# A hybrid RWKV-7 / short-convolution decoder step: V turned two chunks at a time, states in the other weight buffer

### What is the reference?

```python
def _rwkv7_time_mix(h, wkv0, shift0, mu, w_rkv, w0, w1, w2, a0, a1, a2, g1, g2,
                    k_k, k_a, r_k, ln_w, ln_b, w_o):
    ...
    def step(S, inp):
        r_t, d_t, k_t, v_t, kk_t, b_t = inp
        S = (S * d_t[..., None, :]
             + jnp.einsum('bhij,bhj->bhi', S, -kk_t)[..., None] * b_t[..., None, :]
             + v_t[..., :, None] * k_t[..., None, :])
        return S, jnp.einsum('bhij,bhj->bhi', S, r_t)
    ...
    mean = jnp.mean(y, axis=-1, keepdims=True)
    var = jnp.mean(jnp.square(y - mean), axis=-1, keepdims=True)
    yn = ((y - mean) * lax.rsqrt(var + GN_EPS)).reshape(bsz, t_len, D_MODEL)
    ...
    o = ((yn + bonus.reshape(bsz, t_len, D_MODEL)) * g.astype(f32)).astype(h.dtype)
    return o @ w_o, S_fin.astype(wkv0.dtype), h[:, -1].astype(shift0.dtype)

def _trunk(x, wkv_in, shift_in, conv_in, p):
    for i in range(DEPTH):
        x = x + 0.5 * _swiglu(_rmsnorm(x, ...), p['ffn_w_gu'][i, 0], p['ffn_w_down'][i, 0])
        hn = _rmsnorm(x, p['mix_norm'][i])
        ...   # i = 0: _rwkv7_time_mix, i = 1: _short_conv_mix
        x = x + out
        x = x + 0.5 * _swiglu(_rmsnorm(x, ...), p['ffn_w_gu'][i, 1], p['ffn_w_down'][i, 1])
```

### What does the change do?

The second half of the states goes to raw buffer 1, as soon as slot 15 has been split from it. The slots of w_o are loaded in the order 0, 2, 1, 3 (before: 0, 1, 3, 2); slot 1 comes after the last store of a state, and is split in quarters in the group norm, not ahead of the chain. Six turns of V replace eleven: the 64 columns of two chunks are turned together. ScalarE copies the whole for the later chunk, whose rows lie right, and then moves the lower rows to the upper half for the earlier one, in two copies. A fourth V tile lies in `w_hi` 1.

```diff
-        uv = [at(f"uv{i}", [P, PAIRS, HD], start=q + (0, 2048, 16384)[i]) for i in range(3)]
+        uv = [at(f"uv{i}", [P, PAIRS, HD], start=(q, q + 2048, q + 16384, raw_start + 12 * BIG * P)[i]) for i in range(4)]
...
-        s0s = [at(f"s0_{i}", [P, SPC, PAIRS, HD], start=(e_start, raw_start)[i]) for i in range(2)]
+        s0s = [at(f"s0_{i}", [P, SPC, PAIRS, HD], start=(e_start, raw_start + 4 * BIG * P)[i]) for i in range(2)]
... mix_sp
             load_states(0)
-            load_slot(sp, "wo", 1)
+            sp.wait_ge(lo_ready, MIXB + 18)
+            load_states(1)
             sp.wait_ge(inv_large, 2 * (C - 2) + 1)
             sp.dma_start(tt_dram[1:9].rearrange("c h s t -> (c h) (s t)"), gt[0][:, :]).then_inc(inv_stored[0], 16)
-            sp.wait_ge(lo_ready, MIXB + 19)
-            load_states(1)
-            load_slot(sp, "wo", 3)
+            load_slot(sp, "wo", 2)
             for i in range(2, CHUNKS):
...
             sp.wait_ge(seq_stored, 16 * SEQS)
-            load_slot(sp, "wo", 2)
+            load_slot(sp, "wo", 1)
+            load_slot(sp, "wo", 3)
...
+        TURNS = [(9, 10), (0,), (1, 2), (3, 4), (5, 6), (7, 8)]
+        TURN_OF = {c: n for n, cs in enumerate(TURNS) for c in cs}
+        TURN_AT = {0: 2, 3: 3, 5: 4, 7: 5}
... chain_pe (uv[c % 3] is uv[c % 4] everywhere)
-            def turn_v(i):
-                c = ORDER[i]
-                if i:
-                    pe.wait_ge(v_turned, i)
+            def turn_v(n):
+
+                c = TURNS[n][0]
+                if n:
+                    pe.wait_ge(v_turned, n)
...
-                            last = pe.matmul(PS[rows, 6, p * HD:p * HD + HD], vy[rows, p, (c - 1) * C:(c + 1) * C], eye,
+                            last = pe.matmul(PS[rows, 6, p * HD:p * HD + HD], vy[rows, p, c * C:(c + 2) * C], eye,
...
                 if i + 1 < CHUNKS:
-                    pe.wait_ge(v_turned, i + 2)
+                    pe.wait_ge(v_turned, TURN_OF[ORDER[i + 1]] + 1)
...
-                if i + 2 < CHUNKS:
-                    turn_v(i + 2)
+                if i in TURN_AT:
+                    turn_v(TURN_AT[i])
... mix_act, in the loop over p of the group norm
                 act.activation(tmp[6 + p % 2][:, :NY], PS[:, p % 4, :NY], ACT.Square).then_inc(yc_sq, 1)
+                if p >= 4:
+                    q = slice((p - 4) * 4 * P, (p - 3) * 4 * P)
+                    act.wait_ge(raw_full[1], 16 * ((MIXB + 17) // 2) + 16)
+                    act.activation(whi[1][:, q], raw[1][:, q], ACT.Copy).then_inc(wo_hi if p < 7 else hi_ready, 1)
... chain_act (take_v is called for 0 and 1 ahead of the chain, then if i in TURN_AT)
+            def take_v(n):
+                act.wait_ge(turn_done, n + 1)
                 src = PS[:, 6, :].rearrange("p (a b) -> p a b", b=HD)
+                for c in reversed(TURNS[n]):
+                    if 4 <= c < PCHUNKS:
+                        act.wait_ge(y_done, POS[c - 4] + 1)
+                    dst = uv[c % 4] if c < PCHUNKS else uvs[c - PCHUNKS]
+                    if c == TURNS[n][-1] and c:
+                        act.activation(dst[:, :, :], src, ACT.Copy)
+                        continue
                     for hh in range(2):
                         rows = slice(HD * hh + C, HD * hh + 2 * C)
+                        came = rows if c == 0 else slice(HD * hh, HD * hh + C)
+                        last = act.activation(dst[rows, :, :], src[came], ACT.Copy)
+                last.then_inc(v_turned, 1)
...
             take_gate(3)
-            split(17)
... mix_dve
+            def wo_low(q):
+                c = slice(q * 4 * P, (q + 1) * 4 * P)
+                dve.wait_ge(wo_hi, q + 1) if q < 3 else dve.wait_ge(hi_ready, MIXB + 17 + 1)
+                dve.tensor_tensor(wlo[1][:, c], raw[1][:, c], whi[1][:, c].bitcast(F32),
+                                  ALU.subtract).then_inc(wo_lo if q < 3 else lo_ready, 1)
+
             for p in range(PAIRS):
...
                 dve.tensor_tensor(ar[:, 1, p, YC:], PS[:, p % 4, :NY], gate[:, p, 14:], ALU.mult).then_inc(yc_ready, 1)
+                if p >= 5:
+                    wo_low(p - 5)
             link(dve, dve.memset(rstd[:, :NY], 0.0))
             dve.wait_ge(gn_root, 1)
             dve.reciprocal(rstd[0:HEADS, :NY], ms[0:HEADS, :NY]).then_inc(gn_inv, 1)
+            wo_low(3)
... chain_dve
             dve.memset(st[0][:], 0.0).then_inc(st_ready, 1)
-            split(17)
```

More of the change, by code:

```diff
@@ L1009, in build_program @@
         gn_used = sem("gn_used")
+        wo_hi = sem("wo_hi")
+        wo_lo = sem("wo_lo")
         def chain_pe(pe, gate_group):
@@ L1016, in uv_of @@
                 c = ORDER[i]
-                return uv[c % 3] if c < PCHUNKS else uvs[c - PCHUNKS]
-            def turn_v(i):
-                c = ORDER[i]
-                if i:
-                    pe.wait_ge(v_turned, i)
+                return uv[c % 4] if c < PCHUNKS else uvs[c - PCHUNKS]
+            def turn_v(n):
+                c = TURNS[n][0]
+                if n:
+                    pe.wait_ge(v_turned, n)
                 else:
@@ L1370, in chain_act @@
         def chain_act(act, take_gate, split):
-            def take_v(i):
-                c = ORDER[i]
-                act.wait_ge(turn_done, i + 1)
+            def take_v(n):
+                act.wait_ge(turn_done, n + 1)
                 src = PS[:, 6, :].rearrange("p (a b) -> p a b", b=HD)
-                if c == 0:
+                for c in reversed(TURNS[n]):
[5 more added lines that the diff above has]
+                        continue
                     for hh in range(2):
                         rows = slice(HD * hh + C, HD * hh + 2 * C)
[L1378 to L1384, removed]
+                        came = rows if c == 0 else slice(HD * hh, HD * hh + C)
+                        last = act.activation(dst[rows, :, :], src[came], ACT.Copy)
+                last.then_inc(v_turned, 1)
             def mask(k):
@@ L1413, in chain_act @@
                     act.wait_ge(u_done, 2 * i + g + 1)
-                    dst = uv[c % 3] if c < PCHUNKS else uvs[c - PCHUNKS]
+                    dst = uv[c % 4] if c < PCHUNKS else uvs[c - PCHUNKS]
                     act.activation(dst[HD:HD + C, 4 * g:4 * g + 4, :],
@@ L1417, in chain_act @@
                         .then_inc(uv_act, 1)
-                if i + 2 < CHUNKS:
-                    take_v(i + 2)
+                if i in TURN_AT:
+                    take_v(TURN_AT[i])
                 if 1 <= i <= SEQS:
```

### What does the profiler show before the change?

The page is one execution under the profiler, slowest core; times in us unless marked ns, Lnnn a source line. Parts: engine busy times, 40 slices in busy tenths (PEclk is TensorE's granted clock), DMA queues, the critical chain, the costliest instruction groups (busy, mean ns, idle before and its releaser), DMA issues.

```text
span 1426.7 us, 28494 instructions
## 1 busy us (share of the span) xinstructions
PE 1369.5 (96%) x11734; PEld 1335.0 (94%) x11734; DVE 856.3 (60%) x1298; ACT 580.6 (41%) x757; POOL 23.7 (2%) x38
## 2 busy tenths in 40 slices
PE   5999999698999998999999999999999999999997
PEld 5999999588899885999999999999999999999996
DVE  5555544677995576755555555555457866555543
ACT  6333333376543423533333343333333345333332
POOL 0000000302000000000000000000000000000000
PEclk9999999899998999999999999999999999999998
DMA  6433344332234111344434444443444444444342
GB/s 230 147 136 132 129 139 141 118 120 89 77 122 167 36 41 45 137 140 148 144 140 134 160 152 147 147 146 128 144 168 148 148 147 148 147 147 147 122 143 98
DMA packets 44221, 188.98 MB, mean 132 GB/s; under 512 B 15889, under 2 KB 17297, under 8 KB 28017
## 3 DMA queue, kind: packets, MB, share of 16 engines
q1 hardware_dynamic: 44144, 187.89, 38.4%
HBM read 182.65 MB, written 5.22 MB: 132 GB/s over the span
## 4 chain that ended last, share of the span: by engine, by line
PE 88%; DVE 6%; ACT 3%; issue 1%; POOL 1%; DMA 1%; SPq 0%; DVEq 0%; ACTq 0%
PE psum L342 49%; PE psum L374 22%; PE psum L512 4%; PE psum L867 2%; PE psum L822 2%; DVE w_lo L256 2%; ACT w_hi L251 1%; PE psum L1057 1%; PE psum L1126 1%; PE psum L957 1%; PE psum L1090 1%; PE psum L1075 1%; PE psum L941 1%; DVE gt L1476 1%; DVE outer L1469 1%
## 5 line engine op out<-in xcount | busy, mean ns | idle before, releaser
L256 DVE TENSOR_TENSOR w_lo<-w_raw,w_hi 128x2048 fp32r<-128x2048 f32 (+1 forms) x187 | 386.7, 2068 | 223.0 <-ACT w_hi L251 222.7
L342 PE MATMUL psum<-x_hi,w_hi 128*128 128x322 f32 (+2 forms) x1600 | 499.3, 312 | 16.7 <-DVE w_lo L256 16.7
L251 ACT ACTIVATE w_hi<-w_raw 128x2048 fp32r<-128x2048 f32 (+1 forms) x187 | 324.1, 1733 | 445.9 <-PE psum L342 227.2
L342 PE MATMUL psum<-x_hi,w_lo 128*128 128x322 f32 (+2 forms) x1600 | 500.4, 313 | 0.0
L342 PE MATMUL psum<-x_lo,w_hi 128*128 128x322 f32 (+2 forms) x1600 | 500.3, 313 | 0.0
L342 PEld LDWEIGHTS psum<-x_hi,w_hi 128*128 128x128 f32 x1600 | 303.7, 190 | 18.4 <-DVE w_lo L256 18.3
L342 PEld LDWEIGHTS psum<-x_hi,w_lo 128*128 128x128 f32 x1600 | 302.5, 189 | 0.0
L342 PEld LDWEIGHTS psum<-x_lo,w_hi 128*128 128x128 f32 x1600 | 301.5, 188 | 0.2
L374 PE MATMUL psum<-h_hi,w_lo 128*128 128x322 f32 (+2 forms) x704 | 219.8, 312 | 0.0
L374 PE MATMUL psum<-h_lo,w_hi 128*128 128x322 f32 (+2 forms) x704 | 219.2, 311 | 0.0
L374 PE MATMUL psum<-h_hi,w_hi 128*128 128x322 f32 (+2 forms) x704 | 218.8, 311 | 0.0
(11 more groups left out here) (228 smaller groups left out, 1408.7 us busy)
## 6 DMA issues: line engine op xcount, KB each, us to landing
w_raw<-in_gu SPq DMA_DIRECT2D x88, 1024.0 KB, 4.7
w_raw<-in_down SPq DMA_DIRECT2D x64, 704.0 KB, 4.1
w_raw<-in_mix SPq DMA_DIRECT2D x16, 1024.0 KB, 4.8
w_raw<-in_scin SPq DMA_DIRECT2D x12, 1024.0 KB, 4.7
w_raw<-in_wo SPq DMA_DIRECT2D x4, 1024.0 KB, 4.9
w_raw<-in_scout SPq DMA_DIRECT2D x4, 1024.0 KB, 4.9
s<-in_wkv SPq DMA_DIRECT2D x8, 256.0 KB, 3.3
out_wkvs<-s SPq DMA_DIRECT2D x8, 256.0 KB, 2.0
```

Of the source, the lines that this page charges most:

```text
L251: act.activation(whi[par][:, :tiles * P], raw[par][:, :tiles * P], ACT.Copy).then_inc(hi_ready, 1)
L256: dve.tensor_tensor(wlo[par][:, :n], raw[par][:, :n], whi[par][:, :n].bitcast(F32), ALU.subtract).then_inc(lo_ready, 1)
L342: last = pe.matmul(PS[:, banks[j], :n], w[:, (2 * k + j) * P:(2 * k + j + 1) * P], v[:, k, :n], start=(k == 0 and i == 0), stop=(k == KT - ...
```

### How long did it take before?

| what | value |
|---|---|
| median of 3 runs | 1426.49 us |
| the profiled execution: its time, its span | 1428.53 us, 1426.7 us |
| busy share of the span | PE 96%, DVE 60%, ACT 41%, POOL 2% |
| granted clock of TensorE, mean | 0.985 |
| turn of one chunk: matmuls, time on PE | 32, 1.08 us |
| seven chunks in a row, 470.65 to 527.18 us | 8.08 us each |
| ACT busy in 503 to 511 us, about one chunk | 2.72 us of 8.00 |
| ACT copy of one turn, 128x512 | 0.60 us |
| ACT copy of 32 partitions twice (chunk 0) | 1.19 us for both |
| split of w_o's second slot: ACT at 447.54, DVE at 449.48 | 1.91 us, 2.29 us |

### What did the forecast say?

The prediction took TensorE's work to bound the chunk chain. It summed 4.3 us for the turns and 1.8 us for the states' wait and clock, less 0.2 us for the quarters, to 5.9 us: 1420.6 us, range 1416.3 to 1422.6.

### Faster or slower?

The kernel needs nearly the same time, 0.17% less.

The changed kernel takes 1424.88 us, median of 20 executions (1422.12 to 1427.52), against 1426.53 us for the kernel before (20 executions, 1423.75 to 1429.14). The ratio is 0.9983, interval 0.9977 to 0.9989, so about 2.4 us faster (1.6 to 3.3). That is outside the forecast range of 1416.3 to 1422.6 and under half of the forecast gain of 5.9 us.

The account below looks back on a forecast made before the run.

Parts of the forecast that it names:

- In the chain TensorE is the bound, and each of five dropped turns gives back 0.85 us: Chunk chain: TensorE limits it, a turn is worth 0.75 to 0.92 us, five dropped turns take 4.3 us off the path.
- The wait for the states goes, and a small part runs at full clock: Ahead of the chain: the 1.30 us wait goes, the clock falls about as before; 1.3 to 2.3 us saved, 1.8 summed.
- The quarters of w_o in the group norm cost 0.2 us.: Group norm: quarters of the 1.91 us split, 0.48 us each, fit ScalarE's gaps; 0.2 us charged.
- the way to slower: Group norm: w_o's second slot lands late, holding ScalarE before a square on the path for over 8 us; 1430 us.
- the case in which the gap alone brings the clock down: Ahead of the chain: without the gap 7.01 us become about 3.9, some 0.8 saved behind; 1417 us, chance 0.25.

### Why was the prediction wrong?

The direction was right, the size was not: 5.9 us faster was forecast, and 2.4 us (1.6 to 3.3) was measured. The main cause is that the chunk chain is limited by how fast TensorE gets its instructions and not by how long it works, so that a good part of the TensorE time taken out of it comes back as waiting. In the trace of the kernel with only the turns changed TensorE worked 4.58 us less in the chain than in a trace with all eleven turns, and the chain was 2.04 us shorter.

Two fillers, idle products whose result nobody reads, were put into the five chain steps of the changed kernel that had lost their turn. With 5.6 us of products of 128x128 by 512 columns (the wide filler, 40 instructions) it took 1425.37 us, against 1424.88 and 1425.33 us without; with 5.1 us of products of 32x32 by 64 columns (the small filler, 640 instructions) it took 1435.43 us.

1. **"In the chain TensorE is the bound, and each of five dropped turns gives back 0.85 us" (4.3 us).** This is the step that failed. The price came from one step of the kernel before that had no turn, the last but one, 7.16 us against 7.91 and 8.08 us. In the changed kernel two of the new turnless steps took 6.58 and 7.05 us, but two took 7.66 and 8.04 us, with TensorE standing 0.70 and 0.92 us in the middle of a group, where no semaphore is waited for. With the turns changed and nothing else the kernel was 0.1 to 2.7 us faster (ratio 0.9990), not 4.3. That TensorE was busy for 7.9 of 8.1 us looked like a bound by work. It was not: the wide filler gave turnless steps as much work as the old turn (1.13 against 1.08 us), with 8 instructions in place of 64, and from the second such step on they took 7.6 to 7.7 us, not 8.08.

   Why the shortfall is as large as it is stays open. Six turns in place of eleven are 320 instructions fewer, and at the 16 to 17 ns that an added one cost with the small filler they would be worth 5 us or more. They were worth 2.7 us at most. Seven steps in a row took 8.08 us each on average in the trace of the kernel before, and the same seven 7.80 us in that with the states and w_o changed alone, which has the same TensorE instructions there. So the supply is not equally fast in every execution; why fewer instructions gave so little is not shown.

   The chain of waits of the kernel before already held the sign of this:

```profile
508.63 0.18 issue
508.82 0.33 PE psum L1090 x3
...
516.57 0.36 issue
516.93 0.48 PE psum L1090 x9
...
524.46 0.20 issue
524.65 0.62 PE psum L1090 x14
```

   Three steps in a row TensorE stands still inside `step_s`, with 3, then 9, then about 16 matmuls of it left. A stop that moves by 6 or 7 matmuls, 12 to 14 instructions, at every step does not belong to a place in the program, but to a fixed number of instructions somewhat shorter than the step. By the trace such a step has 525 instructions of TensorE: 257 matmuls, 257 weight loads and 11 waits. The page of the profile has the instruction queue at 57 packets and 0.93 MB before, and 56 and 0.92 MB after, 16 KB each. The Trainium skill, "Runtime: NRT & Kernel Launch", section "Instruction fetch mechanics", says that engines stream instructions in blocks of 16 KiB, 256 instructions, and that the cost of a block boundary is mostly hidden. The size agrees with the packets here, and with the stop: two blocks are 512 instructions, 13 fewer than a step. That it is hidden does not hold in this chain: by the fillers 256 instructions cost 4.0 to 4.3 us. In the traces of the whole chain 19 packets came in 74.77 us before, 18 in 71.71 us after, 18 in 71.95 us with the wide filler and 20 in 81.04 us with the small one, always one in 3.9 to 4.1 us.

2. **"The wait for the states goes, and a small part runs at full clock" (1.8 us).** The mechanism was read rightly: the clock did fall without the 1.3 us gap, in the middle of unbroken thin products. The Trainium skill, "TensorE: Matmul & The Clock Gate", Part 1, says that activity releases the throttle; where the 16-column products with the states ran, the trace with the states and w_o alone has TensorE busy 8.00 of 8.00 us at 0.50, so being busy by the profile's count did not release it. The size was wrong: this term was worth nothing that could be measured. With the states and w_o changed alone the kernel took the time of the kernel before (ratio 1.0000, 0.9991 to 1.0009). In its trace the low stretch began earlier and lasted into the chain, and the way from the first product with the states to step 1 took 18.2 us against 17.9 us with the wait; in the two traces of the changed kernel it took 17.1 and 18.5 us.

3. **"The quarters of w_o in the group norm cost 0.2 us."** They cost 0.24 us in both traces of the changed kernel (22.32 and 22.31 us from the first product of the group norm to the first with w_o, against 22.08 us), and 0.7 us with the states and w_o alone (22.78 us). One visible part is the reciprocal, 0.34 us behind the root because VectorE was in its quarter. The load of w_o's slot 1, feared as the way to slower, was in time: ScalarE's first quarter followed its square without a wait.

4. **Not forecast: a fall of the clock inside the chain.** In both traces of the changed kernel TensorE was busy only 2.48 of 3.40 us around one of the stops, and then ran at 0.50; the step took 9.04 us instead of 7.99. In the kernels with either half of the change alone it did not happen in the one trace that there is of each. What it costs on average stays open: over all executions the mean clock was 0.985 and 0.984 for the changed kernel, 0.985 for the kernel before and 0.986 with the wide filler, whose trace has no fall in the chain.

The number for the case in which the gap alone brings the clock down, 1417 us, was not met in any kernel: without the gap the clock fell all the same.

### What carries over to other kernels?

Where TensorE runs hundreds of small products in straight-line code, count its instructions as well as its busy time: in this chain an added one cost 16 to 17 ns, and a stop marked "issue" that moves by a fixed number of instructions from step to step is the sign. There TensorE time taken away is not time saved. Nor is the price of an added instruction safe for one that is taken away: 320 fewer gave 0.1 to 2.7 us, at most 8 ns each. Before a gap is priced with the clock behind it, look whether the products that follow bring the clock back at all.

### What did the runs show of the hardware?

- 5.6 us of 128x128 by 512-column products put into the chain cost 1.4 us (0.9993 against 0.9983 of the kernel before), and 5.1 us of 32x32 by 64-column products in the same places cost 10.1 us more than those.
- Stops of TensorE inside the chain without a wait for a semaphore lasted from 0.14 us (kernel before) to 1.65 us (small filler).
- 64x64 products of 16 columns kept TensorE busy for 8.00 of 8.00 us at a granted clock of 0.50, without the clock coming back.
- The time of a kernel whose chain is limited in this way varies: 35 executions of the kernel before on one chip lay between 1423.67 and 1430.27 us, and two traces of the same TensorE instructions in the chain, before and with the states and w_o alone, needed 74.77 and 72.79 us for it. The 19 instruction packets of that stretch took 1.8% of the time of the 16 DMA engines in the first and 1.6% in the second, about 1.1 and 1.0 us each; that this is why the supply differs is not shown.
